# Gated embedding of the first layer on raw fp32 weights, three chunks to a place of the weight ring

### What does this kernel compute?

```python
for i in range(DEPTH):                      # 2 layers, d = 1024, 512 tokens, fp32
    h = h + 0.5 * swiglu(rmsnorm(h, gain[i, 0]), w_ffn_in[i, 0], w_ffn_out[i, 0])
    h = h + attention(rmsnorm(h, gain[i, 1]), ...)
    h = h + 0.5 * swiglu(rmsnorm(h, gain[i, 2]), w_ffn_in[i, 1], w_ffn_out[i, 1])
    gate = sigmoid(rmsnorm(h, gain[i, 3]) @ w_ple_gate[i] + b_ple_gate[i])
    h = h + gate * (p[i] @ w_ple_proj[i])   # proj is 256 x 1024, gate is 1024 x 1024
```

### What was edited?

The ten chunks of projection and gate are no longer split. TensorE multiplies `w_raw` with a plain fp32 activation (`x_f`, written in place of the high part; `p_raw` for the projection), one matmul of 184 columns for a block. The casts, the subtractions, the split of p, the low part of the gate's activation, and the side copies and additions of both stages are gone. The ten chunks lie three to a place of the ring, in its `w_raw`, `w_hi` and `w_lo` buffers, so they take four turns of the ring where they took ten. ScalarE's and VectorE's orders are written anew: while the projection runs they split the first four chunks of the third feed-forward. The diff, cut to its core:

```diff
-            _stage(("proj", _l), [DT] * 2, _raw)
-            _stage(("gate", _l), [DT] * DT, _raw)
+            _stage(("proj", _l), [DT] * 2, True)
+            _stage(("gate", _l), [DT] * DT, True)
...
+N_GATE, N_IN2 = FIRST["proj", 0], FIRST["in", 2]
+GATE_TRIPLES = -(-(N_IN2 - N_GATE) // 3)
+def _turn(n):
+    if n < N_GATE:
+        return n - N_WIN
+    if n < N_IN2:
+        return N_GATE - N_WIN + (n - N_GATE) // 3
+    return N_GATE - N_WIN + GATE_TRIPLES + n - N_IN2
+def later(n, turns):
+    return max(k for k in range(n, N_ATTN + 1) if _turn(k) <= _turn(n) + turns)
...
+def place_of(n):
+    if N_GATE <= n < N_IN2:
+        return _triple(n), (n - N_GATE) % 3
+    return _triple(n), 0
...
+    RAW_BEFORE.append(_last.get(_at))
...
+    _used = []
+    if not CHUNKS[_n][1]:
+        _halves = [(_at[0], 1), (_at[0], 2)]
+        _used = [_last[_h] for _h in _halves if _h in _last]
+        _last.update({_h: _n for _h in _halves})
+    HI_BEFORE.append(max(_used) if _used else None)
...
+        x_f = place("x_f", (P, DT, XB), F32, [c[0] - DT * XB * 4])
...
             while Ahead.hi <= min(upto, N_SPLIT - 1):
                 n = Ahead.hi
                 Ahead.hi += 1
+                if CHUNKS[n][1]:
+                    continue
...
-                if BEFORE[n] is not None:
-                    act.wait_ge(chunk_done, BEFORE[n] + 1)
+                if HI_BEFORE[n] is not None:
+                    act.wait_ge(chunk_done, HI_BEFORE[n] + 1)
                 act.copy(w_buf[i][1][:, 0:size], w_buf[i][0][:, 0:size]).then_inc(hi_ready, 1)
...
         def ahead_of(n):
             if n < N_WIN - RING:
                 return n + RING
-            return min(n + RING_WIN - 1, N_ATTN + RING - 1 if n < N_ATTN else N_SPLIT)
+            if n >= N_ATTN:
+                return min(n + RING_WIN - 1, N_SPLIT)
+            if n < N_WIN or later(n, RING_WIN - 1) >= N_ATTN:
+                return min(n + RING_WIN - 1, N_ATTN + RING - 1)
+            return later(n, RING_WIN - 1)
+        def ready_after(n):
+            k = n
+            while HI_BEFORE[k + 1] is None or HI_BEFORE[k + 1] <= n:
+                k += 1
+            return k
...
         def x_wait(pe, nu, k):
-            pe.wait_ge(xl_ready, nu * DT + k + 1)
+            if nu == 3:
+                pe.wait_ge(xh_ready, nu * DT + k + 1)
+            else:
+                pe.wait_ge(xl_ready, (nu - (nu > 3)) * DT + k + 1)
...
+            dst = x_f[:, m, 0:W] if nu == 3 else x_parts(nu, m)[0]
+            act.activation(dst, src, ACT.Identity, scale=gain).then_inc(xh_ready, 1)
...
-            norm_dve_low(dve, nu, m)
+            if nu != 3:
+                norm_dve_low(dve, nu, m)
             norm_dve_add(dve, nu, m)
...
                         bank = (B_G, B_U)[u % 2] + u // 2
-                        before = (("wo", 0, 4 + WO_BANK.index(bank)) if f == 1 else
-                                  ("gate", 0, 4 + bank))
-                        pe.wait_ge(side_used, SIDE[before] + 1)
+                        if f == 1:
+                            early = SIDE["wo", 0, 4 + WO_BANK.index(bank)]
+                            pe.wait_ge(side_used, early + 1)
+                        else:
+                            pe.wait_ge(z_ready, 4 + bank + 1)
...
-                if f == 1 and m == DT // 2:
-                    act.wait_ge(p_in[0], 16)
-                    act.copy(pw[:, :, 0:W], p_raw[:]).then_inc(p_hi_ready, 1)
...
             for m in range(DT):
-                split_lo(dve, n0 + 4 * m + RING_WIN - 3)
+                split_lo(dve, later(n0 + 4 * m, RING_WIN - 3) if f == 1 else
+                         n0 + 4 * m + RING_WIN - 3)
                 residual_dve(dve, "out", f, m, B_OUT + m % 2, 0.5)
                 norm_dve(dve, nu, m)
-                if f == 1 and m == DT // 2:
-                    dve.wait_ge(p_hi_ready, 1)
-                    dve.tensor_tensor(pw[:, :, W:W2], p_raw[:], pw[:, :, 0:W].bitcast(F32),
-                                      ALU.subtract).then_inc(p_lo_ready, 1)
...
+        def gate_block(pe, bank, n, b, x, first, last):
+            return pe.matmul(ps[:, bank, 0:W], raw_of(n)[:, b * P:(b + 1) * P], x, start=first,
+                             stop=last)
...
             n0, nu = FIRST["proj", 0], 3
-            pe.wait_ge(p_lo_ready, 1)
+            pe.wait_ge(p_in[0], 16)
             for m in range(DT):
                 n = n0 + m // 4
                 if m % 4 == 0:
                     weights_wait(pe, n)
                 if m >= 4:
-                    pe.wait_ge(side_used, SIDE["proj", 0, m - 4] + 1)
+                    pe.wait_ge(ple_ready, m - 3)
                 for e in range(PT):
-                    mm = block(pe, WIN, m % 4, n, m % 4 * PT + e, pw[:, e, :], e == 0,
-                               e == PT - 1)
+                    mm = gate_block(pe, m % 4, n, m % 4 * PT + e, p_raw[:, e, :], e == 0,
+                                    e == PT - 1)
                 mm.then_inc(chunk_done if m % 4 == 3 else proj_done, 1)
             n0 = FIRST["gate", 0]
             for m in range(DT):
                 weights_wait(pe, n0 + m)
-                pe.wait_ge(side_used, (SIDE["proj", 0, m + 4] if m < 4 else
-                                       SIDE["gate", 0, m - 4]) + 1)
+                if m < 4:
+                    pe.wait_ge(ple_ready, m + 5)
+                else:
+                    pe.wait_ge(z_ready, m - 3)
                 for k in range(DT):
                     if m == 0:
                         x_wait(pe, nu, k)
-                    mm = block(pe, WIN, m % 4, n0 + m, k, x_of(nu, k), k == 0, k == DT - 1)
+                    mm = gate_block(pe, m % 4, n0 + m, k, x_f[:, k, 0:W], k == 0, k == DT - 1)
                 mm.then_inc(chunk_done, 1)
                 if m == 0:
                     norm_pe(pe, nu)
...
                     act.wait_ge(chunk_done, FIRST["proj", 0] + m // 4 + 1)
                 else:
...
-                side_copy(act, ("proj", 0, m), ps[:, m % 4, W:W2])
-                split_hi(act, n0 + 3 + m // 2)
-            def side(m):
-                act.wait_ge(chunk_done, n0 + m + 1)
-                side_copy(act, ("gate", 0, m), ps[:, m % 4, W:W2])
-            side(0)
+                act.copy(ple[:, m, :], ps[:, m % 4, 0:W]).then_inc(ple_ready, 1)
+                if m % 2 == 1:
+                    split_hi(act, N_IN2 + m // 2)
             norm_act_end(act, nu)
             for m in range(DT + 2):
-                if 0 < m < DT:
-                    side(m)
                 if 0 < m < DT + 1:
                     z = g_win[(m - 1) % 2][:]
                     act.wait_ge(z_ready, m)
                 if m > 1:
                     act.wait_ge(h_new, H0["gate", 0] + m - 1)
                     norm_act(act, nu + 1, m - 2)
-                if m < DT:
-                    split_hi(act, ahead_of(n0 + m))
+                if 0 < m < DT + 1:
+                    split_hi(act, ready_after(n0 + m - 1))
         def gate_dve(dve):
             n0, nu = FIRST["gate", 0], 3
-            for m in range(DT):
-                side_add(dve, ("proj", 0, m), ps[:, m % 4, 0:W], ple[:, m, :])
-            split_lo(dve, n0 + LO_AHEAD_GATE - 1)
-            side_add(dve, ("gate", 0, 0), ps[:, 0, 0:W], g_win[0][:])
+            split_lo(dve, N_IN2 + DT // 2 - 1)
             norm_dve_end(dve, nu)
             def finish(m):
             for m in range(DT + 2):
                 if m < DT:
                     z = g_win[m % 2][:]
-                    if m > 0:
-                        if m > 1:
-                            dve.wait_ge(t_ready, m - 1)
-                        side_add(dve, ("gate", 0, m), ps[:, m % 4, 0:W], z)
-                    dve.tensor_tensor(z, z, inv_of(WIN), ALU.mult).then_inc(z_ready, 1)
+                    dve.wait_ge(chunk_done, n0 + m + 1)
+                    if m > 1:
+                        dve.wait_ge(t_ready, m - 1)
+                    dve.tensor_tensor(z, ps[:, m % 4, 0:W], inv_of(WIN), ALU.mult
+                                      ).then_inc(z_ready, 1)
                 if 0 < m < DT + 1:
                     finish(m - 1)
                 if m > 1:
                     dve.wait_ge(h_new, H0["gate", 0] + m - 1)
                     norm_dve(dve, nu + 1, m - 2)
-                split_lo(dve, n0 + m + LO_AHEAD_GATE)
+                    split_lo(dve, ready_after(n0 + m - 2))
...
-                elif before is not None and before < N_SPLIT and PLACE[n][1] == 0:
+                elif before is not None and not CHUNKS[before][1] and PLACE[n][1] == 0:
                     split_wait(sp, before)
```

More of the change, by code:

```diff
@@ L121 @@
 LO_COUNT, _c = {}, {True: 0, False: 0}
+HI_COUNT = {}
 for _n in range(N_SPLIT):
-    _c[_n in BY_DVE] += 1
-    LO_COUNT[_n] = _c[_n in BY_DVE]
+    if not CHUNKS[_n][1]:
+        HI_COUNT[_n] = len(HI_COUNT) + 1
+        _c[_n in BY_DVE] += 1
+        LO_COUNT[_n] = _c[_n in BY_DVE]
 N_WIN, N_ATTN = FIRST["in", 1], FIRST["kqv", 1]
```

(36 more changed lines are left out.)

### What did one profiled run look like?

The page is one execution under the profiler, slowest core; times in us unless marked ns, Lnnn a source line. Parts: engine busy times, 40 slices in busy tenths (PEclk is TensorE's granted clock), DMA queues, the critical chain, the costliest instruction groups (busy, mean ns, idle before and its releaser), DMA issues.

```text
span 1152.4 us, 15166 instructions; the slowest of 8 cores (1140.7 to 1152.4 us)
## 1 busy us (share of the span) xinstructions
PE 1052.4 (91%) x5705; PEld 873.1 (76%) x5705; DVE 597.0 (52%) x1138; ACT 535.9 (47%) x998; POOL 304.8 (26%) x143
## 2 busy tenths in 40 slices
PE   3999999999999999898859999987999999778996
PEld 1788888888888878666759999977999898675331
DVE  5422222222211126888577997768999575574001
ACT  4422232222333334776557765666766455453101
POOL 3444444443544444333230000000000016550000
PEclk9999999999999999999999999998999999888999
DMA  7332333322332433323229985875786778957997
GB/s 213 92 92 92 97 99 96 92 69 78 94 94 89 125 107 105 96 82 89 82 82 298 259 232 156 230 230 176 223 252 189 202 216 254 311 165 238 331 322 266
DMA packets 58616, 190.64 MB, mean 165 GB/s; under 512 B 6960, under 2 KB 7856, under 8 KB 58544
## 3 DMA queue, kind: packets, MB, share of 16 engines
q1 hardware_dynamic: 56032, 184.41, 53.0%
q10 hardware_dynamic: 2512, 5.28, 1.7%
HBM read 189.40 MB, written 0.26 MB: 165 GB/s over the span
## 4 chain that ended last, share of the span: by engine, by line
PE 71%; DVE 12%; DMA 7%; ACT 6%; issue 3%; POOL 1%; ACTq 0%; SPq 0%; DVEq 0%
PE ps L485 18%; PE ps L497 11%; PE ps L493 11%; PE ps L492 11%; PE ps L486 8%; DMA w_raw<-in_w 5%; PE ps L1683 4%; PE ps L1057 2%; DVE w_lo L455 2%; PE ps L1059 2%; PE ps L1058 2%; DVE q_b L1513 2%; DMA h<-in_x 1%; POOL w_lo L455 1%; DVE sum_sq L595 1%
## 5 line engine op out<-in xcount | busy, mean ns | idle before, releaser
L455 POOL TENSOR_TENSOR w_lo<-w_raw,w_hi 128x1024 fp32r<-128x1024 f32 (+2 forms) x132 | 299.5, 2280 | 433.9 <-ACT w_hi L450 433.9
L450 ACT CAST w_hi<-w_raw 128x1024 fp32r<-128x1024 f32 (+2 forms) x294 | 277.6, 959 | 210.5 <-PE ps L497 186.4
L492 PE MATMUL ps<-x_hi,w_hi 128*128 128x512 f32 x416 | 166.9, 401 | 19.5 <-DVE x_lo L578 19.5
L485 PE MATMUL ps<-xw,w_hi 128*128 128x368 f32 x544 | 166.5, 379 | 11.5 <-DVE xw L578 5.3
L455 DVE TENSOR_TENSOR w_lo<-w_raw,w_hi 128x1024 fp32r<-128x1024 f32 (+2 forms) x162 | 174.7, 1100 | 1.2 <-ACT w_hi L450 1.0
L497 PE MATMUL ps<-x_hi,w_lo 128*128 128x512 f32 x416 | 165.8, 402 | 0.0
L493 PE MATMUL ps<-x_lo,w_hi 128*128 128x512 f32 x416 | 165.7, 398 | 0.0
L486 PE MATMUL ps<-xw,w_lo 128*128 128x184 f32 x544 | 138.6, 255 | 0.0
L485 PEld LDWEIGHTS ps<-xw,w_hi 128*128 128x128 f32 x544 | 108.5, 200 | 13.7 <-DVE xw L578 6.1
L492 PEld LDWEIGHTS ps<-x_hi,w_hi 128*128 128x128 f32 x416 | 78.7, 189 | 41.9 <-ACT w_hi L450 13.6
L486 PEld LDWEIGHTS ps<-xw,w_lo 128*128 128x128 f32 x544 | 109.9, 202 | 0.3
(11 more groups left out here) (221 smaller groups left out, 1689.0 us busy)
## 6 DMA issues: line engine op xcount, KB each, us to landing
w_raw<-in_w SPq DMA_DIRECT2D x261, 512.0 KB, 5.8
w_raw<-in_w SPq DMA_DIRECT2D x48, 384.0 KB, 4.5
w_raw<-in_w SPq DMA_DIRECT2D x48, 320.0 KB, 3.5
w_spare<-in_w SPq DMA_DIRECT2D x21, 512.0 KB, 12.3
bias_a<-in_bias_a ACTq DMA_DIRECT2D x16, 192.0 KB, 5.8
h<-in_x ACTq DMA_DIRECT2D x4, 512.0 KB, 14.4
bias_b<-in_bias_b SPq DMA_DIRECT2D x1, 736.0 KB, 5.5
gate_row<-in_gate_row SPq DMA_DIRECT2D x2, 128.0 KB, 6.7
```

The source lines that it names most:

```text
L450: act.copy(w_buf[i][1][:, 0:size], w_buf[i][0][:, 0:size]).then_inc(hi_ready, 1)
L455: eng.tensor_tensor(w_buf[i][2][:, 0:size], w_buf[i][0][:, 0:size], w_buf[i][1][:, 0:size].bitcast(F32), ALU.subtract).then_inc(done, 1)
L485: pe.matmul(ps[:, bank, 0:W2], hi, x[:, 0:W2], start=first, stop=False)
L492: pe.matmul(ps[:, bank, :], hi, x[0], start=first, stop=False)
```

### How fast was the old version?

| | us |
|---|---|
| time, median of 2 runs (range) | 1154.39 (1153.57 to 1155.22) |
| time of the profiled execution | 1154.24 |
| its span, slowest core (core 7) | 1152.4 |
| spans of the eight cores | 1140.7 to 1152.4 |
| PE busy | 1052.4 (91%) |
| DVE busy | 597.0 (52%) |
| ACT busy | 535.9 (47%) |
| chain that ended last: PE / DVE / DMA / ACT | 71% / 12% / 7% / 6% |

### Did it help?

New time over old: 1.0032, so close to no change.

| | before | changed |
|---|---|---|
| time, median (range, runs) | 1154.72 (1150.67 to 1251.87, 42) | 1158.26 (1155.31 to 1235.11, 43) |
| ratio to before, 95% interval | 1 | 1.0032 (1.0023 to 1.0040) |
| spans of the eight cores, profiled execution | 1140.7 to 1152.4 | 1143.7 to 1158.3 |
| PE busy, slowest core | 1052.4 (91%) | 1069.8 (92%) |
| DVE busy | 597.0 (52%) | 578.6 (50%) |

The kernel became slower by 0.3%: 3.7 us by the ratio (2.7 to 4.6), 3.5 us by the two medians. That lies inside the stated band of 2%, but outside the range of 1140 to 1156 us and on the other side of the forecast. The highest values in the ranges are runs in which one die ran slower; the ratio leaves them out.

A forecast was written before the change was run, and what follows sets the result against it. It took VectorE to set the gate's pace before the change and TensorE to be the limit behind 806 us. 7.9 - 2.4, less 0 to 3, gave about 4 us, about 12 with prompt chunks; put at 6.5: 1148 us, range 1140 to 1156.

The forecast's parts named there:

- stated band of 2%: Whole kernel: time within 2% of before, chance 0.94; faster or slower by over 2%, 0.03 each.
- ScalarE would wait for a chunk in front of the output stage's last side copy: Ahead of the gate: ScalarE waits there for the third feed-forward's first chunk, landing from 764 us.
- it would wait for the next three between the projection's copies: Projection: ScalarE waits for three more chunks, each landing 1.5 us after the other, between copies that free banks.
- 0 to 3 us: Start of the gate: loss subtracted for its later start, estimated at 3 us later than before.
- 7.9 us come back between the gate's end and the fifth chunk: Third feed-forward's start: TensorE's 5.47 us wait goes, with some 2.4 us of products at the lower clock behind it.
- plain fp32 costs 0.31 us a block against 0.28, 2.4 us in all: Projection and gate: a plain fp32 block takes 0.31 us against 0.28, so 80 blocks lose 2.4 us.
- prompt chunks would give about 12 us: Ahead of the gate: if chunks land without delay, the whole gain is about 12 us.
- a gate 4 us earlier: Start of the gate: prompt chunks would start it 4 us earlier than before.
- The 6.5 us on which the forecast settled: Whole kernel: gain chosen, beside a sum of about 4 us and about 12 with prompt chunks.
- the difference made by then stays to the end: Behind 806 us: TensorE is the limit, so the gain stays.
- The slower side: Projection: slower cores' chunks land several us later still, TensorE idles some 10 us, then lower clock; 1159 us.

### Why was the prediction wrong?

**The main cause.** ScalarE casts the weights of the third feed-forward and also empties TensorE's PSUM banks, in one order. The change put the casts of chunks that had not landed ahead of work that TensorE was waiting for: once before the projection's copies (ScalarE idle 15.35 us, TensorE 11.61 us on the slowest core), once before the last gate tile's sigmoid (ScalarE idle 5.88 us). In the mean of the eight cores the gate started 6.9 us later than before, and from its end to the fifth chunk of the third feed-forward only 2.4 us came back. With the casts of both places moved behind that work, and VectorE's subtractions of the same chunks with them, the kernel took 1139.48 us, 0.9877 of before, where the change as made stands at 1.0032. Moving those ahead of the gate alone gave 0.9923, the one at the gate's end alone 0.9989; the steps of 1.09% and 0.43% add up to 1.52%, against 1.55% for both, but the ratios of the three trials are known only to 0.2 to 0.4% either way. How the second loss divides between ScalarE's wait and VectorE's subtraction of the same chunk in front of the last tile (about 1.2 us) was not tried apart.

**That ScalarE would wait for a chunk in front of the output stage's last side copy** was right, and it is the larger of the two losses. That it would wait for the next three between the projection's copies was not: they had landed by then, and their casts stood there as work of 1.1 us each. The size was wrong. The forecast had the chunk land at 764 us and the gate start 3 us later than before, so 5.7 us behind the landing. On core 0 it landed at about 763 us and the gate started at 770.6 us, 4.9 us later than before on that core; on core 5 it landed at 767.4 us and the gate started at 775.5 us. In the mean the start moved by 6.9 us. The term was "0 to 3 us" and should have been 7. Of the 3.9 us above its upper end the landing gave 1.7 (765.7 us in the mean of the cores, where one core's rate had given 764). The other 2.2 are what stood in series behind the landing, 7.6 to 8.1 us on every core: the cast, the side copy, the last output tile and the copies, and half a projection at the lower clock (5.25 us for sixteen records, against 2.68). With the first cast alone put behind the second projection copy, the chunk landed at 765.2 us, and the gate started 3.9 us after it.

**That 7.9 us come back between the gate's end and the fifth chunk** was the step that failed most: 2.4 us came back. The forecast took TensorE's wait of 5.47 us at the start of the third feed-forward, and the lower clock behind it, to go because VectorE has less to do. That part holds: with the eighth chunk's cast and subtraction outside the gate, and no other edit, the stretch fell from 17.1 to 10.6 us, which is 8.9 us less than the 19.5 us of before. The step overlooked that ScalarE and VectorE would split the eighth chunk inside the gate. The rule that chooses how far to split asks only when the `w_hi` and `w_lo` buffers are free, not when `w_raw` is, and the last gate chunk lies in that very `w_raw`. The chunk lands 6 us after the gate's end, and the last tiles stand behind it. This was to be read from the diff.

**That plain fp32 costs 0.31 us a block against 0.28, 2.4 us in all,** held in size: without gaps 97 records took 15.28 us, which is 0.156 us from one start to the next, 0.31 us a block. The Trainium skill, page "FP8 and Floating Point Precision", section "TensorE Precision Notes", has true fp32 as four passes through the array. An estimate from that page, with one column for each cycle at the 2.4 GHz level, is 4 x 184 columns, 0.307 us, and the trace agrees. In the kernel before, one fp32r product of 184 columns took 0.08 us to the start of the next, about a quarter of it. Plain fp32 was no loss in the end: the gate took 20.5 us against 20.7, since before it had spent part of its time at the lower clock (mean granted clock over the gate 0.85 to 0.92 on the eight cores, against 0.98 to 1.00 now).

**That prompt chunks would give about 12 us** was close, but not by its terms: 7.9 us back, 2.4 lost to fp32 and a gate 4 us earlier add up to 9.5. With both waits moved the fifth chunk started 14.2 us earlier than before (792.7 against 806.9): 7.2 us came back behind the gate, the gate lost nothing (20.4 us against 20.7), and it started 6.7 us earlier. The time fell by 14.2 us (0.0123 of 1152.5), with an interval of 9.5 to 18.8. The 6.5 us on which the forecast settled, too, are more than its own sum gives (2.5 to 5.5).

**That the difference made by then stays to the end** held on both sides as far as the intervals tell: 4.3 us later at the fifth chunk gave 3.7 us (2.7 to 4.6), 14.2 us earlier gave 14.2 us, and with the casts ahead of the gate moved alone 10.1 us earlier gave 8.9 us (5.8 to 12.0). That the middle pair agrees to a tenth is luck.

**The slower side** was seen with the right mechanism (chunks later still, the lower clock) and a time of 1159 us, against 1158.26 measured. But it was given as the exception, and the range of 1140 to 1156 us left it out. It named only the wait at the projection, and not the second loss, so that its number came within 1 us is in part luck. With the two sizes as measured, a loss of 6.9 us and a return of 2.4, the sum is a loss of 4.5 us.

### What carries over to other kernels?

When one engine prepares data ahead and also frees what another engine needs now, its order is part of the critical path: for every prefetch step, ask when its data can land at the earliest, and put it behind all work that is ready by then. A "free to fill" rule must name every buffer of the place, the landing buffer too, and the last tile before a stage's end is where a missed one costs most. Price a wait on a slow core and with all that stands behind it in series: here each us of a later landing came back whole at the start of the gate, and 7.6 to 8.1 us of work stood between the two.

### What did the runs show of the hardware?

In the changed kernel, copies whose data lay in PSUM since 758.9 us ran at 770.0 us, behind one cast that waited. The Trainium skill, page "PSUM — Partial Sum Buffer", section "Engine vs sequencer instructions", calls ScalarE's queue strictly first in, first out; the trace agrees.

Not expected was how unequal the granted clock is under the same load. Two cores of the changed kernel in the same execution and stretch, core 5 and then core 6 (us, busy us of PE, PEld, DVE, ACT and POOL, granted clock, DMA share, GB/s):

```profile
1070.00:1090.00 20.00, 20.00 (x80) 6.24 (x78) 1.44 (x5) 3.20 (x7) 0.00 (x0) 0.81 1.01 346
```

```profile
1070.00:1090.00 20.00, 20.00 (x96) 6.50 (x94) 1.45 (x3) 2.21 (x6) 0.00 (x0) 1.00 1.01 344
```

TensorE is busy throughout on both, and one is granted 0.81 of full speed, which is neither of its two levels, the other 1.00. It is no mixture of stretches: from 1090 to 1120 us core 5 shows 0.81 again. Core 4, its neighbour, had 0.81 as well, the other six cores 1.00. Core 5 took 49.3 us for the input products of the last feed-forward (1067.8 to 1117.0 us) and core 4 took 48.3 us; the other six took 40.5 to 40.6 us, as all eight did before the change. Core 7 reached the fifth chunk of the third feed-forward 0.2 us before core 5 (813.6 and 813.8 us) and ended at 1151.5 us, core 5 at 1158.3 us; so the lower clock is most of what parts the slowest core from the rest in this execution. Nothing of the change explains it, as the kernel before shows the same: in one of its executions beside the experiments cores 0 and 6 had a mean clock of 0.958 and took 1153.5 and 1154.9 us, the other six 1139.0 to 1149.3 us. Which cores get the lower clock differs from run to run, and why it was granted stays open.
